# Six position bias buffers instead of three, constant tables as one transfer and whole-tile state stores in a hybrid decoder layer on eight Trainium2 cores

## The chip, the cores and the metric

The kernel runs on the 8 cores of one Trainium2 chip. Each core runs the same program on its own tokens, and no core sends anything to another. Time is device microseconds (us) of the slowest core. The engines are TensorE (PE in the rows, PEld for its weight loads), VectorE (DVE), ScalarE (ACT), GpSimd (POOL) and SyncE (SP), which here does little but issue DMAs.

## The reference

One step of a decoder layer for a prompt of 1024 tokens and for 8 decode sequences of 8 new tokens each. With `d = 1024`:

```python
h = rmsnorm(x, g_pre_mix);  z = h @ w_in          # 1024 -> 7 groups of 512: rq rk rv rg aq ak av
# 8 retention heads: rotary q, k; chunks of 128, decaying state S
o = (q k^T * decay) v + (q S) * cross_decay;      S_new = S * g^C + sum(k v * k_decay)
ro = groupnorm(o) * g_ret * silu(rg)
# 8 attention heads: dilated windows (128,1) (512,4) (2048,16), T5 relative-position bias,
# the three softmaxes merged by their denominators
s = q k^T + bias[bucket(distance)];   masked outside the window
mix = concat(ro, ao) @ w_out;         x = x + rmsnorm(mix, g_post_mix)
f = silu(h gate) * (h up) @ w_down    # h = rmsnorm(x, g_pre_ffn), width 2816
y = x + rmsnorm(f, g_post_ffn)        # also out: final states, new keys and values, shifted caches
```

## The kernel before, in words

Each core owns 128 prompt tokens and one decode sequence. For retention and attention it also needs keys and values of the whole window, so it projects all 1024 window tokens (8 tiles of 128) and its 8 sample tokens through the weights of rk and rv (and most of ak, av). These "split" groups are computed as three fp32r products (high by high, low by high, high by low: L1358 for the first two tiles, L1413 for the rest). For that, `high(t)` on ScalarE (L827) rounds tile t into `h_hi`, and `low(t)` on GpSimd (L733) makes the rest `h_lo` from tile 2 on. The groups of own tokens alone (rq, rg, aq) multiply `x_mine` by a weight tile `w_two` (L1386).

Every engine has one instruction order, written out by hand, and waits on semaphores. There is no scheduler. SP issues nearly all DMAs, in one order, so a wait in it holds back every transfer behind it. Weights pass in 22 units through a ring of 6 slots (`load_piece(n)`, L563); units 0 to 3 are rk, 4 to 7 rv, 8 and 9 rq, 16 on ak and av. Window tiles pass through 3 buffers `x_in` (`load_x(t)`, L570): from tile 3 on a load waits until ScalarE has squared tile t-3 for its norm (L819) and its low part is made.

The order of stages on TensorE: rk for tiles 0 to 7, rv, rq, rg and aq, ak with the retention products between, av with the prompt's attention scores between (L1516 scores, L1562 transposes, L1543 decode bias), decode attention, output projection, FFN (L1687, L1699).

The position bias of a head is a Toeplitz matrix. The core computes 8 rows of values into `row`, stores them to a scratch tensor `tab` in DRAM (L628) and reads each head's 128 x 704 matrix back with a stride of one element (`load_bias`, L648, two transfers a head). GpSimd adds the padding mask `pad` (L792), VectorE adds scores and bias into `S_sb` (L1219) and counts `E_ready`. There are three bias buffers, so head h waits in SP's order for `E_ready` of head h-3.

`dist_s_in` (L666, 1.6 MB) is the pattern for the decode bias. Three engines convert it; VectorE's share (L1245) stands in its order ahead of `h_left` (L548), a copy that frees a transpose bank for TensorE.

Of the kernel before, what the change touches and what calls it, by code (L numbers as in the profile page):

```python
# [114 lines left out]
def shape_constants(core):  # L115
# [36 lines left out]
    c["c_pad"] = np.where(tokens[FIRST_KEY:] < 0, NEG, 0.0).astype(np.float32)  # L152
# [6 lines left out]
    c["c_logs"] = np.repeat(LOGS[:, None], NH, 1)  # L159
# [4 lines left out]
    "y": (128, KT, NT), "state_p": (128, NPAIR, HD), "state_s": (128, NPAIR, HD),  # L164
    "k_prompt": (128, NPAIR, OWN), "v_prompt": (OWN, WID),
    "ks_sample": (L - DEC_T, WID), "k_new": (128, NPAIR, DEC_T), "vs_sample": (L, WID),
}

# [36 lines left out]
def hymba_layer(nc, A):  # L205
# [39 lines left out]
    ident, flip, ones = (mem.new(n, [128, 128]) for n in ("ident", "flip", "ones"))  # L245
    mask = mem.new("mask", [128, 2, NT])
# [4 lines left out]
    ROPE = mem.region(4 * (PT + 1) * 3 * HD // 2)  # L251
    rope = mem.at("rope", [128, PT + 1, 3, HD // 2], ROPE)
    gain_v = mem.new("gain_v", [128, PT + 1, NH])
    grown = mem.new("grown", [128, 2, NPAIR])
    mhalf_eps = mem.new("mhalf_eps", [128, NH + 1])
    mhalf, eps = mhalf_eps[:, 0:NH], mhalf_eps[:, NH:NH + 1]
    g_pre_mix, g_post_mix, g_pre_ffn, g_post_ffn = (
        mem.new(n, [128, KT]) for n in ("g_pre_mix_t", "g_post_mix_t", "g_pre_ffn_t", "g_post_ffn_t"))
    g_row = mem.new("g_row", [128, WID])
# [36 lines left out]
    bias = [mem.at(f"bias{i}", [128, NKEY], FREE + i * 4 * NKEY) for i in range(3)]  # L296
# [53 lines left out]
    g_landed, ident_landed = map(sem, ("g_landed", "ident_landed"))  # L350
# [7 lines left out]
    pad_landed, bias_landed, bias_ready = sem("pad_landed"), sems("bias_landed", 3), sem("bias_ready")  # L358
# [191 lines left out]
    with nc.Block() as block:  # L550

        @block.sync
        def _(sp):
# [43 lines left out]
            sp.dma_start(ident[:, :], A["c_ident"]).then_inc(ident_landed, 16)  # L597
            for dst, src in ((rope[:, :, :, :], "c_rope"), (gain_v[:, :, :], "c_gain_v"),
                             (grown[:, :, :], "c_grown"), (mask[:, :, :], "c_mask"), (flip[:, :], "c_flip"),
                             (g_post_mix[:, :], "g_post_mix"), (g_pre_ffn[:, :], "g_pre_ffn"), (g_post_ffn[:, :], "g_post_ffn"),  # L600
                             (g_row[:, :], None)):
                src = A["g_ret"].partition_broadcast(128) if src is None else A[src]
                sp.dma_start(dst, src).then_inc(tabs_landed, 16)  # L603
            sp.wait_ge(one_set, 2)
            for r in range(2):
                sp.dma_start(diagonal(S_dec, r), A["state_ret"].rearrange("(p r) d e -> r d p e", r=2)[r]).then_inc(state_landed, 16)
# [9 lines left out]
            sp.dma_start(turn_q[:, :, :, :], A["c_turn"]).then_inc(mine_landed, 16)  # L616
            def rest_of(cache):
                return A[cache][REST:L, :].rearrange("(g x) c -> g (x c)", x=16)[:, WIDE * WID:].rearrange("g (x c) -> g x c", x=4)

            tab_on_its_way = False  # L620
            for n in range(RING_W, UNITS):
                load_piece(n)
                if n in COPY_AFTER:
                    for _ in range(8):
                        copy_window()
                    if not tab_on_its_way:
                        sp.wait_ge(row_ready, 3)
                        sp.dma_start(tab, row[:, :]).then_inc(tab_stored, 16)  # L628
                        tab_on_its_way = True
                if n == unit_of(AK, 3):  # L630
                    sp.wait_ge(own_out, 1)
                    sp.dma_start(pad[:, :], A["c_pad"].partition_broadcast(128)).then_inc(pad_landed, 16)
                if n == UNITS - 3:
# [5 lines left out]
                    for i in range(PER_T):  # L639
                        sp.dma_start(rel3[i * ROWS:i * ROWS + N_BUCKETS, :], A["rel_bias"]).then_inc(rel3_landed, 16)  # L640
                        sp.dma_start(rel3[i * ROWS + N_BUCKETS:i * ROWS + ROWS, :], A["c_logs"]).then_inc(rel3_landed, 16)
                    sp.dma_start(whose[:, :], A["c_whose"]).then_inc(rel3_landed, 16)

            def load_bias(h):
                if h >= 3:
                    sp.wait_ge(E_ready, h - 2)
                for at, n, cols in ((EVEN_W, OTHER_KEYS, slice(0, OTHER_KEYS)), (0, SEQ // 2, slice(OTHER_KEYS, NKEY))):
                    sp.dma_start(bias[h % 3][:, cols], bass.AP(tensor=tab.tensor, offset=h * TABW + at, ap=[[1, 128], [1, n]])).then_inc(bias_landed[h % 3], 16)  # L648


# [1120 lines left out]
```

## Time and profile before

| | |
|---|---|
| median of 3 runs (lowest, highest) | 404.29 us (404.09, 405.76) |
| profiled execution | 405.46 us |
| its span on the slowest core (core 2) | 403.7 us, so 1.76 us lie around it |
| spans of cores 0 to 7 | 402.0, 401.3, 403.7, 401.9, 401.6, 401.4, 401.3, 401.5 us |
| busy on core 2 | TensorE 385.5, VectorE 147.1, ScalarE 93.1, GpSimd 68.9 us |

The span runs from a core's first to its last instruction. Rows are of core 2 unless a row names another. Idle time of an engine stands in square brackets with what ended it. An issue of a DMA on SP (SPq) is an instruction too; its transfer lands later. The number in a buffer's name is left out.

### The profile page before, as it was taken

What the parts mean: (1) busy time and instruction counts of PE and PEld (TensorE: products, weight loads), DVE (VectorE), ACT (ScalarE), POOL (GpSimd) and SP (SyncE); (2) the same over time, 40 slices, a digit from 0 to 9 for tenths busy, and PEclk for the clock granted to TensorE, in tenths of its full rate; (3) what the DMA queues carried; (4) which work ended last, traced back from release to release, by engine and by line L of the source; (5) the groups of instructions that cost most, each with busy time, mean ns of one, the idle gap of its engine ahead of it and who ended that gap; (6) DMA issues with size and microseconds to landing.
All of it is one profiled execution on the core that took longest, in us unless ns stands there. A gap on an engine that the chain in (4) does not pass through costs nothing.

```text
span 403.7 us, 6637 instructions; the slowest of 8 cores (401.3 to 403.7 us)
## 1 busy us (share of the span) xinstructions
PE 385.5 (95%) x2830; PEld 341.8 (85%) x2830; DVE 147.1 (36%) x314; ACT 93.1 (23%) x183; POOL 68.9 (17%) x61
## 2 busy tenths in 40 slices
PE   4998999999999999999989999989999999999992
PEld 3777886777879999989757779989999999999992
DVE  0749798710213562642524232036212212200004
ACT  2737313000000432001156233436000000021110
POOL 1039835500002100123416100000000000000002
PEclk9799999999999999999999999999999999999998
DMA  6985306998019879983995536999999999927001
GB/s 176 267 223 189 115 1 165 210 163 190 7 60 304 299 178 161 165 225 110 181 207 141 192 151 198 320 332 340 342 337 345 337 322 320 355 78 263 2 0 55
DMA packets 24223, 80.99 MB, mean 201 GB/s; under 512 B 7518, under 2 KB 11742, under 8 KB 19865
## 3 DMA queue, kind: packets, MB, share of 16 engines
q1 hardware_dynamic: 24050, 80.44, 70.0%
q8 instruction: 22, 0.36, 0.4%
q10 hardware_dynamic: 144, 0.14, 0.1%
q14 instruction: 7, 0.06, 0.1%
HBM read 79.14 MB, written 9.76 MB: 220 GB/s over the span
## 4 chain that ended last, share of the span: by engine, by line
PE 83%; SPq 5%; DMA 4%; ACT 3%; DVE 3%; POOL 1%; issue 1%
PE psum L1413 36%; PE psum L1687 19%; PE psum L1699 10%; PE psum L1629 4%; DMA w_raw<-w_in 2%; SPq L603 2%; DMA x_in<-x_win 2%; PE psum L1386 2%; PE psum L1562 2%; PE psum L1516 1%; PE psum L1529 1%; PE psum L1482 1%; PE psum L1431 1%; PE psum L1543 1%; PE psum L1342 1%; ACT w_hi L844 1%
## 5 line engine op out<-in xcount | busy, mean ns | idle before, releaser
L1687 PE MATMUL psum<-h,gu 128*128 128x136 f32 x704 | 82.2, 280 | 1.1 <-ACT h L967 1.1
L1687 PEld LDWEIGHTS psum<-h,gu 128*128 128x128 f32 x704 | 81.8, 190 | 1.4 <-issue 1.3
L1413 PE MATMUL psum<-w_hi,h_hi 128*128 128x512 f32 x160 | 66.3, 414 | 1.3 <-POOL h_lo L733 1.3
L1413 PE MATMUL psum<-w_hi,h_lo 128*128 128x512 f32 x160 | 63.2, 395 | 0.0
L1413 PE MATMUL psum<-w_lo,h_hi 128*128 128x512 f32 x160 | 63.0, 394 | 0.0
L1699 PE MATMUL psum<-f_t,wd 128*128 128x136 f32 x352 | 40.9, 279 | 0.0
L1699 PEld LDWEIGHTS psum<-f_t,wd 128*128 128x128 f32 x352 | 40.8, 190 | 0.0
L844 ACT ACTIVATE w_hi<-w_raw,g_pre_mix_t 128x512 fp32r<-128x512 f32 x32 | 20.9, 714 | 80.9 <-DMA w_raw<-w_in 80.9
L1413 PEld LDWEIGHTS psum<-w_hi,h_hi 128*128 128x128 f32 x160 | 30.1, 188 | 8.7 <-POOL h_lo L733 1.8
L1413 PEld LDWEIGHTS psum<-w_hi,h_lo 128*128 128x128 f32 x160 | 30.0, 188 | 7.1
L1413 PEld LDWEIGHTS psum<-w_lo,h_hi 128*128 128x128 f32 x160 | 30.2, 189 | 5.6
L806 POOL TENSOR_TENSOR yg<-yg,rb 128x272 f32<-128x272 f32 x1 | 1.3, 1296 | 171.7 <-DVE rb L1277 171.7
L1037 DVE SCALAR_TENSOR_TENSOR w_lo<-w_raw,g_pre_mix_t,w_hi 128x512 fp32r<-128x512 f32 x32 | 24.3, 812 | 13.6 <-ACT w_hi L844 13.6
L1313 DVE TENSOR_TENSOR gate<-psum,rb 128x136 f32<-128x136 f32 x22 | 6.6, 299 | 52.4 <-PE psum L1687 52.3
L1386 PE MATMUL psum<-x_mine,w_two 128*128 128x136 f32 x192 | 22.7, 280 | 0.0
L978 ACT ACTIVATE s_t<-gate 128x136 f32<-128x136 f32 x22 | 7.0, 316 | 67.7 <-DVE gate L1313 67.7
L1386 PEld LDWEIGHTS psum<-x_mine,w_two 128*128 128x128 f32 x192 | 22.4, 190 | 0.0
L1413 PE MATMUL psum<-h_hi,w_hi 128*128 128x356 f32 x64 | 21.4, 334 | 0.0
L1413 PE MATMUL psum<-h_lo,w_hi 128*128 128x356 f32 x64 | 20.8, 325 | 0.0
L1413 PE MATMUL psum<-h_hi,w_lo 128*128 128x356 f32 x64 | 20.8, 325 | 0.0
L993 DVE TENSOR_REDUCE ssum<-squares 128x128 f32<-128x1024 f32 (+1 forms) x9 | 16.2, 1804 | 6.0 <-ACT squares L819 6.0
L1111 DVE TENSOR_TENSOR rv<-psum,gain_v 128x512 f32<-128x512 f32 x8 | 5.5, 690 | 35.2 <-PE psum L1413 35.2
(213 smaller groups left out, 480.4 us busy)
## 6 DMA issues: line engine op xcount, KB each, us to landing
gu<-w_gu SPq DMA_DIRECT2D x22, 1024.0 KB, 19.7
wd<-w_down SPq DMA_DIRECT2D x8, 1408.0 KB, 25.0
w_raw<-w_in SPq DMA_DIRECT2D x15, 512.0 KB, 6.3
w_two<-w_in SPq DMA_DIRECT2D x6, 1024.0 KB, 10.1
wo<-w_out SPq DMA_DIRECT2D x8, 512.0 KB, 10.5
ks_sample<-cache_k SPq DMA_DIRECT2D x8, 510.0 KB, 20.9
vs_sample<-cache_v SPq DMA_DIRECT2D x8, 510.0 KB, 17.9
x_in<-x_win SPq DMA_DIRECT2D x7, 512.0 KB, 6.7
```

The source lines that it names most:

```text
L603: sp.dma_start(dst, src).then_inc(tabs_landed, 16)
L844: act.activation(w_hi[unit % RING_W][:, k, :], w_raw[unit % RING_W][:, k, :], ACT.Copy, scale=g_pre_mix[:, K:K + 1]).then_inc(w_hi_ready, 1)
L978: act.activation(s_t[n % 2][:, :], gate3[:, :], ACT.Silu).then_inc(silu_ready, 1)
L993: dve.tensor_reduce(ssum[t % 2][:, 0:n], squares[:, :, 0:n].rearrange("p k n -> p n k"), AXX, ALU.add).then_inc(sum_ready, 1)
L1037: dve.scalar_tensor_tensor(w_lo[slot][:, k, :], w_raw[slot][:, k, :], g_pre_mix[:, K:K + 1], w_hi[slot][:, k, :].bitcast(F32), ALU.mult, A ...
L1313: dve.tensor_tensor(gate3[:, :], gate_up_bank(0, n)[:, 0:NT], rb3[:, :], ALU.mult).then_inc(gate_scaled, 1)
L1386: mm = pe.matmul(z[:, NT * c:NT * c + NT], w_two[slot][:, quarter % 2, k, pair(2 * t + c)], x_mine[:, 2 * quarter + k, :], start=(quarter, ...
L1413: mm = pe.matmul(out, x, w, start=(k, m) == (0, 0), stop=(k, m) == (KT - 1, len(terms) - 1))
L1562: mm = pe.transpose(dst[0:src.shape[1], rows * m:rows * m + rows], src, ident[0:rows, 0:rows])
L1629: mm = pe.matmul(y_bank(d)[:, 0:NT], wo[:, d, k, :], mixT[:, k, :], start=(k == 0), stop=(k == KT - 1))
L1687: mm = pe.matmul(gate_up_bank(i, n)[:, 0:NT], gu[n % len(gu)][:, i, k, :], h2[:, k, :], start=(k == 0), stop=(k == KT - 1))
L1699: mm = pe.matmul(y_bank(d)[:, 0:NT], wd[d % len(wd)][:, k, :], f_t[:, k, :], start=(k == 0), stop=(k == FT - 1))
```

## The change

- **Constant tables.** Ten loads (`ident`, `rope`, `gain_v`, `grown`, `mask`, `flip`, three norm gains, `g_row`) become one, `tables`, 128 rows of 2008 floats (1.03 MB), laid out on the host. Names of the ten are now slices of it. All that waited for them waits for that one transfer.
- **SP's start.** The loads of `S_dec`, `rel` and `dist_in`, which stood ahead of the fourth window tile's load, now stand behind later tiles; `rel` is one load instead of two.
- **Bias buffers.** Six instead of three. Buffers 0 to 2 lie where the work space of `row` was, and are loaded right behind the store of `tab`, in the rq stage: SP waits there for that store. GpSimd pads them right after `rqT`, ahead of the group norm. Buffers 3 to 5 are loaded where 0 to 2 were.
- **Stores.** `state_p` and `state_s` are stored as whole 128 x 512 tiles (one transfer each; four of 64-float rows before). `k_prompt` and `k_new` are one store.
- **Further on.** The loads of bias 3 and 4, with their waits, stood ahead of `dist_s_in` and are gone from there. `pad` is read as 128 full rows instead of one row broadcast. `rel3` takes 3 loads instead of 6. `xres`, the residual, waits for the last head's `E_ready` instead of `tab_stored`.

```diff
-    bias = [mem.at(f"bias{i}", [128, NKEY], FREE + i * 4 * NKEY) for i in range(3)]
+    bias = [mem.at(f"bias{i}", [128, NKEY], at + i % 3 * 4 * NKEY) for i, at in enumerate(3 * [ZS] + 3 * [FREE])]
...
             load_x(2)
-            sp.dma_start(ident[:, :], A["c_ident"]).then_inc(ident_landed, 16)
-            for dst, src in ((rope[:, :, :, :], "c_rope"), (gain_v[:, :, :], "c_gain_v"),
...
-                sp.dma_start(dst, src).then_inc(tabs_landed, 16)
-            sp.wait_ge(one_set, 2)
-            for r in range(2):
-                sp.dma_start(diagonal(S_dec, r), ...).then_inc(state_landed, 16)
-            sp.dma_start(rel[0:N_BUCKETS, :], A["rel_bias"]).then_inc(rel_landed, 16)
-            sp.dma_start(rel[N_BUCKETS:ROWS, :], A["c_logs"]).then_inc(rel_landed, 16)
-            sp.dma_start(dist_in[:, :], A["c_dist_p"]).then_inc(rel_landed, 16)
+            sp.dma_start(tables[:, :], A["tables"]).then_inc(tabs_landed, 16)
             for t in range(3, PT + 1):
                 load_x(t)
...
+                if t == 5:
+                    sp.dma_start(rel[:, :], A["rel_rows"]).then_inc(rel_landed, 16)
+                    sp.dma_start(dist_in[:, :], A["c_dist_p"]).then_inc(rel_landed, 16)
...
+            def load_bias(h):
+                if h >= len(bias):
+                    sp.wait_ge(E_ready, h - len(bias) + 1)
+                for at, n, cols in ((EVEN_W, OTHER_KEYS, slice(0, OTHER_KEYS)), (0, SEQ // 2, slice(OTHER_KEYS, NKEY))):
+                    sp.dma_start(bias[h % len(bias)][:, cols], ...).then_inc(bias_landed[h % len(bias)], 16)
...
                         sp.dma_start(tab, row[:, :]).then_inc(tab_stored, 16)
+                        sp.wait_ge(tab_stored, 16)
+                        for h in range(3):
+                            load_bias(h)
...
-                for r in range(2):
-                    sp.dma_start(A[out][HD * r:HD * r + HD], diagonal(S, r)).then_inc(state_stored, 16)
-            load_bias(3)
+                sp.dma_start(A[out], S[:, :, :]).then_inc(state_stored, 16)
             sp.wait_ge(mixr_ready, 2)
-            sp.wait_ge(state_stored, 64)
-            load_bias(4)
+            sp.wait_ge(state_stored, 32)
             sp.dma_start(dist_s_in[:, :, :], A["c_dist_s"]).then_inc(ds_landed, 16)
...
-            sp.wait_ge(tab_stored, 16)
+            sp.wait_ge(E_ready, NH)
             sp.dma_start(xres[:, :, :], A["x_mine"]).then_inc(xres_landed, 16)
...
+            pool.wait_ge(pad_landed, 16)
+            for h in range(3):
+                add_padding(h)
             for i, (rows, o) in enumerate(((128, oc), (DEC_T, oc_s))):
                 pool.wait_ge(gn_var, i + 1)
...
-            pool.wait_ge(pad_landed, 16)
-            for h in range(NH):
+            for h in range(3, NH):
```

The orders of TensorE, VectorE and ScalarE are as before; SP's and GpSimd's differ. First SP's start, from the load of the third window tile (`x_in_121`; the last row is the load of the fourth, window tile number 3) before:

```order
L570 DMA x_in_121<-x_win 128x1024
L597 DMA ident<-c_ident 128x128
L603 DMA rope<-c_rope 128x864
...
L603 DMA g_row<-g_ret 128x512
L606 DMA S_dec<-state_ret 64x4x64 [waits one_set]
L606 DMA S_dec<-state_ret 64x4x64
L607 DMA rel<-rel_bias 32x8
L608 DMA rel<-c_logs 3x8
L609 DMA dist_in<-c_dist_p 35x960
L570 DMA x_in_119<-x_win 128x1024 [waits first_lo,squared]
```

The same place now, from the third window tile (`x_in_112`) on:

```order
L576 DMA x_in_112<-x_win 128x1024
L603 DMA tables<-tables 128x2008
L576 DMA x_in_110<-x_win 128x1024 [waits first_lo,squared]
L576 DMA x_in_111<-x_win 128x1024 [waits first_lo,squared]
L569 DMA w_raw_67<-w_in 128x1024
L569 DMA w_raw_68<-w_in 128x1024
L576 DMA x_in_112<-x_win 128x1024 [waits lo_ready,squared]
L610 DMA rel<-rel_rows 35x8
L611 DMA dist_in<-c_dist_p 35x960
```

Fifteen issues stood between the third and the fourth window tile's loads; one stands there now.

Second, SP in the rq stage, where `w_two_71` and `w_two_72` are the two weight units of rq (8 and 9), before:

```order
L563 DMA w_two_71<-w_in 128x2x1024 [waits w_used]
L583 DMA ks_sample<-cache_k 16x8160 x8
L628 DMA tab_scratch<-row 8x960 [waits row_ready]
L563 DMA w_two_72<-w_in 128x2x1024 [waits z_done]
L563 DMA w_two_73<-w_in 128x2x1024 [waits w_used]
```

The same place now:

```order
L569 DMA w_two_71<-w_in 128x2x1024 [waits w_used]
L589 DMA ks_sample<-cache_k 16x8160 x8
L634 DMA tab_scratch<-row 8x960 [waits row_ready]
L624 DMA bias_131<-tab_scratch 128x192 [waits tab_stored]
L624 DMA bias_131<-tab_scratch 128x512
L624 DMA bias_132<-tab_scratch 128x192
...
L624 DMA bias_133<-tab_scratch 128x512
L569 DMA w_two_72<-w_in 128x2x1024 [waits z_done]
```

A wait for the store and six loads now stand ahead of rq's second unit.

Third, SP between the stores of the states and the load of the decode pattern, before:

```order
L660 DMA state_s<-S_dec 256x1x64 [waits state_ready]
L660 DMA state_s<-S_dec 256x1x64
L648 DMA bias_140<-tab_scratch 128x192 [waits E_ready]
L648 DMA bias_140<-tab_scratch 128x512
L648 DMA bias_141<-tab_scratch 128x192 [waits E_ready,state_stored,mixr_ready]
L648 DMA bias_141<-tab_scratch 128x512
L666 DMA dist_s_in<-c_dist_s 105x3864
```

The same place now:

```order
L656 DMA k_mine<-akT 512x1x136 [waits ak_out]
L659 DMA state_p<-S_own 128x512 [waits state_ready]
L659 DMA state_s<-S_dec 128x512 [waits state_ready]
L663 DMA dist_s_in<-c_dist_s 105x3864 [waits state_stored,mixr_ready]
L666 DMA vs_sample<-zs_av 8x512 [waits zs_scaled]
```

The two heads' bias loads and their waits for `E_ready` no longer stand ahead of `dist_s_in`; the wait for the stored states stays.

## Rows read from the trace of the kernel before

**Rows 1.** The profile's page: busy time by engine and the chain that ended last.

```profile
PE 385.5 (95%) x2830; PEld 341.8 (85%) x2830; DVE 147.1 (36%) x314; ACT 93.1 (23%) x183; POOL 68.9 (17%) x61
...
PE 83%; SPq 5%; DMA 4%; ACT 3%; DVE 3%; POOL 1%; issue 1%
```

**Rows 2.** What TensorE waited for on core 2: total, times, longest.

```profile
PE psum L1413 <- POOL h_lo L733: 1.3, 1, 1.3
```

**Rows 3.** SP's timeline: start, length, line, transfer, issues in a row.

```profile
7.33 0.65 SPq L603 DMA_DIRECT2D rope<-c_rope  x1
...
16.22 1.44 SPq L606 DMA_DIRECT2D S_dec<-state_ret  x2
...
20.20 3.43 SPq L570 DMA_DIRECT2D x_in<-x_win  x2
```

**Rows 4.** Timeline of the same stretch, engines that make window tiles 0, 2, 3.

```profile
17.05 1.04 ACT L819 ACTIVATE squares<-x_in 128x1024 f32<-128x1024 f32 x1
...
19.64 1.05 ACT L827 CAST h_hi<-x_in 128x1024 fp32r<-128x1024 f32 x1 [0.33 <-DMA x_in<-x_win]
20.84 2.40 POOL L733 TENSOR_TENSOR h_lo<-x_in,h_hi 128x1024 fp32r<-128x1024 f32 x1 [18.39 <-ACT h_hi L827]
24.39 0.39 PE L1413 MATMUL psum<-w_hi,h_hi 128*128 128x512 f32 x1
28.12 1.05 ACT L827 CAST h_hi<-x_in 128x1024 fp32r<-128x1024 f32 x1 [4.87 <-DMA x_in<-x_win]
29.25 2.38 POOL L733 TENSOR_TENSOR h_lo<-x_in,h_hi 128x1024 fp32r<-128x1024 f32 x1 [3.30 <-ACT h_hi L827]
31.68 0.49 PE L1413 MATMUL psum<-w_hi,h_hi 128*128 128x512 f32 x1 [1.32 <-POOL h_lo L733]
```

**Rows 5.** Stretches: length, each engine's busy time, clock, DMA share, GB/s.

```profile
15.00:20.00 5.00, 5.00 (x22) 4.00 (x21) 3.30 (x5) 3.87 (x6) 0.00 (x0) 0.92 1.04 292
20.00:25.00 5.00, 5.00 (x24) 4.12 (x23) 3.81 (x3) 1.76 (x2) 2.40 (x1) 1.00 0.84 183
...
104.00:116.00 12.00, 12.00 (x80) 9.39 (x79) 2.30 (x6) 0.00 (x0) 0.00 (x0) 1.00 0.00 0
```

**Rows 6.** What TensorE waited for on core 0, the core with the next longest span.

```profile
core 0 of [0, 1, 2, 3, 4, 5, 6, 7], span 402.0 us
...
PE psum L1562 <- DVE h_left L548: 0.5, 1, 0.5
```

**Rows 7.** Core 4's timeline: the decode pattern's load, and what waits for it.

```profile
198.10 0.45 SPq L666 DMA_DIRECT2D dist_s_in<-c_dist_s  x1
...
213.02 0.83 DVE L1245 CAST dist_s<-dist_s_in 105x1288 fp32r<-105x1288 f32 x1 [4.29 <-DMA dist_s_in<-c_dist_s]
...
214.37 0.55 PE L1562 MATMUL psum<-ident,S_sb 128*128 128x128 f32 x3 [1.33 <-DVE h_left L548]
```

**Rows 8.** Timeline of core 2: the store of `tab`, rq's units and products.

```profile
75.31 0.31 SPq L628 DMA_DIRECT2D tab_scratch<-row  x1
75.67 45.89 SPq L563 DMA_DIRECT2D w_two<-w_in  x5
...
121.63 10.58 PE L1386 MATMUL psum<-x_mine,w_two 128*128 128x136 f32 x89
```

**Rows 9.** DMA issues between 75.5 and 80 us: KB each, median us to landing.

```profile
w_two<-w_in SPq DMA_DIRECT2D x1, 1024.0 KB, 26.3
```

**Rows 10.** The paddings and their waits: duration min, median, max, first and last start.

```profile
L792 POOL TENSOR_TENSOR bias<-bias,pad x8: 1687/1708/1720, 195.7 to 224.7; 128x704 f32<-128x704 f32 x8
```

**Rows 11.** Timeline of VectorE and TensorE: a slowed group, and the products' reader.

```profile
48.27 4.90 DVE L1037 SCALAR_TENSOR_TENSOR w_lo<-w_raw,g_pre_mix_t,w_hi 128x512 fp32r<-128x512 f32 x4
...
142.37 2.74 DVE L1037 SCALAR_TENSOR_TENSOR w_lo<-w_raw,g_pre_mix_t,w_hi 128x512 fp32r<-128x512 f32 x4 [1.34 <-ACT w_hi L844]
...
148.63 1.28 DVE L1127 TENSOR_TENSOR inT_mate<-psum,mask 128x512 f32<-128x512 f32 x2
155.97 0.33 PE L1482 MATMUL psum<-rv,inT 128*128 128x64 f32 x2
```

More of the change, by code:

```diff
@@ L151, in shape_constants @@
     c["c_dist_p"] = pattern_rows(np.concatenate([even, odd]))
-    c["c_pad"] = np.where(tokens[FIRST_KEY:] < 0, NEG, 0.0).astype(np.float32)
+    c["c_pad"] = np.tile(np.where(tokens[FIRST_KEY:] < 0, NEG, 0.0).astype(np.float32), (128, 1))
     rows = np.concatenate([cache_rows(), L + np.arange(DEC_T)])
@@ L250, in hymba_layer, with table @@
     hs = mem.new("hs", [128, KT, 72], F32R)
[L251 to L255, printed above, removed]
+    sizes = [int(np.prod(shape)) for _, shape in TABLES]
+    ROPE = mem.region(4 * sum(sizes))
+    tables = mem.at("tables", [128, sum(sizes)], ROPE)
+    def table(i):
+        flat, shape = tables[:, sum(sizes[:i]):sum(sizes[:i + 1])], TABLES[i][1]
+        if len(shape) == 1:
+            return flat
+        if len(shape) == 2:
+            return flat.rearrange("p (a b) -> p a b", a=shape[0])
+        return flat.rearrange("p (a b c) -> p a b c", a=shape[0], b=shape[1])
+    rope, gain_v, grown, g_post_mix, g_pre_ffn, g_post_ffn, g_row, mask, ident, flip = (table(i) for i in range(len(TABLES)))
+    mhalf_eps, g_pre_mix = mem.new("mhalf_eps", [128, NH + 1]), mem.new("g_pre_mix_t", [128, KT])
     mhalf, eps = mhalf_eps[:, 0:NH], mhalf_eps[:, NH:NH + 1]
-    g_pre_mix, g_post_mix, g_pre_ffn, g_post_ffn = (
-        mem.new(n, [128, KT]) for n in ("g_pre_mix_t", "g_post_mix_t", "g_pre_ffn_t", "g_post_ffn_t"))
-    g_row = mem.new("g_row", [128, WID])
     V_AT = mem.next
@@ L614, in _ @@
                         load_piece(n)
+                if t == 5:
+                    sp.dma_start(rel[:, :], A["rel_rows"]).then_inc(rel_landed, 16)
+                    sp.dma_start(dist_in[:, :], A["c_dist_p"]).then_inc(rel_landed, 16)
             sp.dma_start(x_mine[:, :, :], A["x_mine"]).then_inc(mine_landed, 16)
             sp.dma_start(turn_q[:, :, :, :], A["c_turn"]).then_inc(mine_landed, 16)
+            sp.wait_ge(one_set, 2)
+            for r in range(2):
+                sp.dma_start(diagonal(S_dec, r), A["state_ret"].rearrange("(p r) d e -> r d p e", r=2)[r]).then_inc(state_landed, 16)
             def rest_of(cache):
                 return A[cache][REST:L, :].rearrange("(g x) c -> g (x c)", x=16)[:, WIDE * WID:].rearrange("g (x c) -> g x c", x=4)
+            def load_bias(h):
+                if h >= len(bias):
+                    sp.wait_ge(E_ready, h - len(bias) + 1)
+                for at, n, cols in ((EVEN_W, OTHER_KEYS, slice(0, OTHER_KEYS)), (0, SEQ // 2, slice(OTHER_KEYS, NKEY))):
+                    sp.dma_start(bias[h % len(bias)][:, cols], bass.AP(tensor=tab.tensor, offset=h * TABW + at, ap=[[1, 128], [1, n]])).then_inc(bias_landed[h % len(bias)], 16)
             tab_on_its_way = False
@@ L778, in _, with add_padding @@
             pool.tensor_tensor(rqT[:, :, :], spun[:, :, :], swung[:, :, :], ALU.add).then_inc(rqT_ready, 1)
+            def add_padding(h):
+                i = h % len(bias)
+                pool.wait_ge(bias_landed[i], 32 * (h // len(bias) + 1))
+                pool.tensor_tensor(bias[i][:, :], bias[i][:, :], pad[:, :], ALU.add).then_inc(bias_ready, 1)
+            pool.wait_ge(pad_landed, 16)
+            for h in range(3):
+                add_padding(h)
             for i, (rows, o) in enumerate(((128, oc), (DEC_T, oc_s))):
@@ L1712, in layouts @@
         "w_down": a["w_down"][0].reshape(FT, 128, KT, 128).transpose(2, 1, 0, 3),
-        "g_ret": a["g_ret"][0].reshape(WID), "rel_bias": a["rel_bias"],
+        "rel_rows": np.concatenate([a["rel_bias"], np.repeat(LOGS[:, None], NH, 1)]),
     }
-    for g in ("g_pre_mix", "g_post_mix", "g_pre_ffn", "g_post_ffn"):
-        shared[g] = a[g][0].reshape(KT, 128).T
+    shared["g_pre_mix"] = a["g_pre_mix"][0].reshape(KT, 128).T
     shared = {n: np.ascontiguousarray(x) for n, x in shared.items()}
@@ L1734, in layouts @@
         }
-        maps.append({**shared, **{n: np.ascontiguousarray(x) for n, x in own.items()}, **shape_constants(c)})
+        made = shape_constants(c)
+        of_table = {**made, **{n: a[n][0].reshape(KT, 128).T for n in ("g_post_mix", "g_pre_ffn", "g_post_ffn")},
+                    "g_row": np.tile(a["g_ret"][0].reshape(1, WID), (128, 1))}
+        own["tables"] = np.concatenate([of_table[n].reshape(128, -1) for n, _ in TABLES], 1)
+        made = {n: x for n, x in made.items() if n not in dict(TABLES)}
+        maps.append({**shared, **{n: np.ascontiguousarray(x) for n, x in own.items()}, **made})
     return maps
@@ L1751 @@
     tokens = lambda y: y.transpose(2, 1, 0).reshape(-1, D_MODEL)
-    state = lambda s: s.reshape(2, HD, NPAIR, HD).transpose(2, 0, 1, 3).reshape(NH, HD, HD)
+    state = lambda s: np.stack([s[HD * r:HD * r + HD, p, HD * r:HD * r + HD] for p in range(NPAIR) for r in range(2)])
     keys = lambda k: k.reshape(2, HD, NPAIR, -1).transpose(3, 2, 0, 1).reshape(-1, NH, HD)
```

60 lines of the change are left out of this document (22 added, 38 removed).

## Prediction

> **What bounds the kernel now.** I read the page first, for the engine that sets the time. TensorE is busy 385.5 of the 403.7 us span of core 2, and carries 83% of the chain that ended last [rows 1]. So only what makes TensorE wait, and not what makes it work, can be changed by an edit that leaves its instructions alone, as this one does. The sum of all such waits, with the start and the end, is 403.7 - 385.5 = 18.2 us.
>
> Second comes the view of waits, for which of these an edited step lies ahead of. On core 2, the slowest, one row answers: TensorE waits 1.3 us in L1413 for `h_lo` [rows 2]. The timelines say why. ScalarE has squared tile 0 at 17.05 + 1.04 = 18.09 us, which is what the load of window tile 3 waits for [rows 4], but SP is still issuing constants: its issues run from `rope` at 7.33 us through `S_dec` at 16.22 us, and only at 20.20 us does it issue that load [rows 3]. Tile 2 landed by 19.64 us; tile 3 lands at 28.12 us, 8.5 us later, and then come ScalarE's rounding (to 29.17 us), GpSimd's rest (29.25 to 31.63 us) and TensorE at 31.68 us, which had been free for 1.32 us, since 30.36 us [rows 4]. To keep it busy, tile 3 must land 1.32 us earlier, by 26.8 us.
>
> Third, the same view on the core with the next longest span. Core 0, at 402.0 us, has no row for that wait; it has one of 0.5 us in L1562 for `h_left` [rows 6]. Core 4 shows its cause: the decode pattern is issued at 198.10 us, VectorE stands 4.29 us until it lands at 213.02 us, the copy queued behind it there is late, and TensorE's transposes wait 1.33 us [rows 7].
>
> **The change, part by part.** *Start.* Fifteen issues between tiles 2 and 3 become one, so SP reaches the load of tile 3 before the squares are done, and the load goes out at about 18.2 us instead of 20.20 us: 2.0 us earlier. What must move after tile 2 lands, at worst, is all of `tables` (1.03 MB) and tile 3 (0.52 MB), 1.55 MB. The bounds are the two stretches around: at 292 GB/s that takes 5.3 us, so tile 3 lands at 24.9 us; at 183 GB/s it takes 8.5 us, and tile 3 lands at 28.1 us, as before [rows 5]. I take nearer the first, 25 to 26 us, because the slow stretch is the one in which SP issued small transfers (`rel`, `dist_in`, the 256-byte rows of `S_dec`), and these are moved away. That is before the 26.8 us needed, so the whole 1.32 us goes; at the slow end none does. The next late thing would be tile 4, whose load is unchanged: it waits for the squares of tile 1, not for SP. The three loads that move behind it are covered: the first result that needs `rel` and `dist_in` is the store of `tab` at 75.31 us [rows 8], and `S_dec` is first used in the retention behind that.
>
> The single transfer can also do harm: tile 2, issued just before, shares the queue with 1.03 MB at once rather than with pieces. Its low part is done at 20.84 + 2.40 = 23.24 us and TensorE takes it at 24.39 us [rows 4], so 1.15 us of delay costs nothing. The quarter of a megabyte that used to be issued late (`g_row`, at the end of the ten) takes 0.9 us at 292 GB/s [rows 5], less than that. I put this at nothing.
>
> *Bias 0 to 2 early.* On SP, a wait for the store of `tab` and six issues now stand ahead of rq's second weight unit and everything behind. The store is issued at 75.31 us and the unit at 75.67 us [rows 8], behind eight copies of the old cache; the unit lands 26.3 us later, at 102.0 us [rows 9]. The store is between nothing and that: at most 102 us. Six issues at 0.72 us (two take 1.44 us, [rows 3]) end at 106.3 us, so the unit is issued then. It is read when rq's first unit is through: rows of 89 products take 10.58 us from 121.63 us, a unit has 32 of them, so at 121.63 + 32 x 10.58 / 89 = 125.4 us [rows 8]. The room is 19.1 us. If the landing takes 26.3 us again, TensorE waits 7.2 us; if the queue is empty, much less than the room. The queue moves nothing at all from 104 to 116 us [rows 5], so the copies are over, and I take no cost. What is queued behind the unit on SP are weights of units whose slots come free later than this, and the same emptiness covers them.
>
> *Paddings early.* GpSimd's three move to behind `pad`'s landing and take 3 x 1.71 = 5.1 us [rows 10], in a stretch in which it had no work; with `pad` issued in the ak stage I expect them from about 142 us. Their old place was hidden as well, since the first transposes wait for ScalarE and not for the bias. VectorE is what they could disturb. In that stretch it makes `w_lo` (142.37 us, 2.74 us for four) and `inT`, ready at 149.91 us; TensorE reads that at 155.97 us [rows 11], a room of 6.06 us. That GpSimd slows it is seen at 48.27 us, where the same four take 4.90 us beside GpSimd's work, 2.16 us more [rows 11]. Bounds: nothing, and all 5.1 us added; both lie within 6.06 us, so no cost.
>
> The Trainium skill (SBUF — State Buffer, section "Who interferes with whom") says that a VectorE instruction with two SBUF inputs contends with a GpSimd instruction that reads SBUF, and that the loser blocks fully for the whole instruction. The slowed four at 48.27 us agree with it [rows 11]. By the rule the move could cost VectorE all three paddings, by the row some 2 us; the sum is the same by both, as the room takes either.
>
> *Stores and the decode pattern.* Four bias issues, two waits for `E_ready` and three issues of stores no longer stand ahead of `dist_s_in`; the wait for the stored states stays. Seven issues at 0.72 us are 5.0 us at most [rows 3]; the least is nothing, should the stores themselves be what is waited for. I take 2 to 3 us, as a state store is one transfer of longer rows now. Either removes core 0's 0.5 us [rows 6] and core 4's 1.33 us [rows 7], of which core 2 has none. The later `xres` is covered by the output projection, whose weights SP issues behind it as before. Fewer `rel3` loads, `pad` in full rows and the joint key store lie beside TensorE's work in queues with room, at nothing; if that room were gone they would cost a fraction of an issue each.
>
> *Sum.* The profiled execution is 405.46 us for a span of 403.7 us. Without the 1.32 us core 2 ends at 402.4 us, and core 0, without 0.5 us, at 401.5 us, so core 2 still sets the time: 405.46 - 1.3 = 404.1 us. That execution is 1.2 us above the median of 404.29 us, so a part of the 1.3 us may be of that execution alone: the typical slowest core may start with less of a wait. I take two thirds of it, 0.9 us, and forecast 404.29 - 0.9 = **403.4 us**. A measurement of this kernel tells about 0.5%, 2.0 us, from no change: faster is below 402.3 us, slower above 406.3 us.
>
> **The rivals.** *Hidden.* Tile 3 still lands at 28 us, since the bytes ahead of it are the same and the queue, not SP, sets it: for this speaks a DMA share of 1.04 and 0.84 in that stretch, against it the rates of 292 and 183 GB/s at those shares [rows 5]. Time 404.3 us.
>
> *More comes back.* The runs' slowest core has both waits, 1.32 us [rows 4] and up to 1.33 us [rows 7]: 404.29 - 2.65 = 401.6 us. For it: both are of the same queue, on every core by turns. Against: no core of this execution shows both in full, and 2.65 us is a seventh of all of TensorE's idle time.
>
> *Slower: rq starves.* SP's wait for the store of `tab` makes rq's second unit late. It decides when the unit lands after 125.4 us, that is when it takes over 19.1 us from an issue at 106.3 us. At the 26.3 us of before [rows 9] it is 7.2 us late: 403.4 + 7.2 = 410.6 us. For it: that landing. Against: it was measured behind eight copies, and the queue is empty afterwards [rows 5].
>
> *Paddings block VectorE.* By the rows, one more slowed group of 2.16 us on top of the 5.1 us makes `inT` 7.3 us late against a room of 6.06 us [rows 10, 11]: 1.2 us, so 403.4 + 1.2 = 404.6 us. Against it: the paddings have to meet every VectorE instruction at its worst. The Trainium skill's rule on the shared port (same page and section) is what it rests on besides.
>
> **How the numbers follow.** Forecast 0.58; hidden 0.17; more comes back 0.15; rq starves 0.05; paddings 0.05. The range for 8 in 10 takes the forecast, the hidden case and the near part of the larger gain: 401.6 to 405.0 us, where the upper end is the hidden case with the scatter of the runs shown. Faster by over 0.5%: the larger gain and the tail of the forecast, 0.18. Slower: rq starves, and a little of the unnamed, 0.06. Within 0.5%: 0.76.
>
> **What would show it.** In the trace after: the load of tile 3 issued at some 18.2 us and landing before 26.8 us, with no wait of L1413 for `h_lo`; the store of `tab` confirmed by 102 us, rq's second unit landing before 125 us and L1386 without a wait; paddings near 142 us and L1482 without a wait; `dist_s_in` 2 to 3 us earlier and no wait of L1562 for `h_left` on any core. The prediction is wrong if tile 2 starts later than 24.4 us for want of its load, if SP stands at `tab_stored` beyond 106 us, or if a wait of TensorE appears that none of these steps names.

## The result and the profile after

The changed kernel takes 409.9 us (median of 6 runs, 407.8 to 411.6) against 405.0 us for the kernel before: ratio 1.010, 95% interval 1.006 to 1.014. It is slower, where 403.4 us and a range up to 405.0 us were forecast. Here and in the comparisons below, runs in which the cores of one die had a lower granted clock throughout than the others are left out.

First the spans of the profiled execution by core:

```profile
core 0: 407.1 us, clock 0.986
core 1: 403.5 us, clock 0.991
core 2: 405.7 us, clock 0.983
core 3: 408.1 us, clock 0.980
core 4: 400.6 us, clock 0.988
core 5: 399.9 us, clock 0.990
core 6: 406.1 us, clock 0.988
core 7: 400.8 us, clock 0.994
```

Before, seven cores lay between 401.3 and 402.0 us. Now three lie below that and four some 4 to 6 us above it, the slowest at the lowest mean clock, 0.980. So a loss strikes some cores and not others, and in the other runs it strikes different ones. (The three fast cores show no gain by themselves: in other runs of the kernel before, cores came down to 398.0 us.) The page of the slowest, core 3, has a new name in the chain that ended last:

```profile
PE 90%; DVE 5%; ACT 2%; DMA 1%; issue 0%; SPq 0%; ACTq 0%
PE psum L1412 37%; PE psum L1686 19%; PE psum L1698 10%; PE psum L1385 5%; PE psum L1628 4%; PE psum L1357 3%; DVE dist_s L1244 2%; PE psum L1515 2%; PE psum L1561 2%; DMA w_raw<-w_in 1%; PE psum L1528 1%; PE psum L1481 1%; PE psum L1430 1%
```

SP's issues are gone from the chain [rows 1], and the conversion of the decode pattern by VectorE, `dist_s`, stands in it with 2% of the span, 8 us. The view of waits on that core says the same from TensorE's side:

```profile
core 3 of [0, 1, 2, 3, 4, 5, 6, 7], span 408.1 us
...
PE psum L1561 <- DVE h_left L554: 4.1, 1, 4.1
```

The wait for `h_lo` [rows 2] is gone on all cores. The wait for `h_left` [rows 6], which was to vanish, is 2.2 to 4.1 us on cores 0, 1, 2, 3 and 6, 1.0 us on core 7, and absent on 4 and 5 alone. The timeline of core 3 at that place, GpSimd, VectorE and TensorE:

```profile
208.82 1.26 POOL L797 CAST dist_s<-dist_s_in 105x1288 fp32r<-105x1288 f32 x1 [13.43 <-DMA dist_s_in<-c_dist_s]
210.04 6.63 POOL L780 TENSOR_TENSOR bias<-bias,pad 128x704 f32<-128x704 f32 x4
...
209.36 7.99 DVE L1244 CAST dist_s<-dist_s_in 105x1288 fp32r<-105x1288 f32 x1
217.28 0.54 DVE L554 COPY h_left<-psum 128x384 f32<-128x384 f32 x1
...
217.88 0.90 PE L1561 MATMUL psum<-tables,S_sb 128*128 128x128 f32 x3 [4.12 <-DVE h_left L554]
```

The pattern is not late: it landed at 208.8 us, before VectorE came to it. But VectorE's conversion of 105 x 1288 numbers takes 7.99 us instead of 0.83 [rows 7]. It ends at 217.35 us, 0.68 us after the end of GpSimd's four paddings (216.67 us). Core 4, which lost nothing, has a gap in that run:

```profile
206.40 1.26 POOL L797 CAST dist_s<-dist_s_in 105x1288 fp32r<-105x1288 f32 x1 [11.78 <-DMA dist_s_in<-c_dist_s]
207.62 3.38 POOL L780 TENSOR_TENSOR bias<-bias,pad 128x704 f32<-128x704 f32 x2
211.65 3.36 POOL L780 TENSOR_TENSOR bias<-bias,pad 128x704 f32<-128x704 f32 x2 [0.65 <-DMA bias<-tab_scratch]
...
209.18 2.51 DVE L1244 CAST dist_s<-dist_s_in 105x1288 fp32r<-105x1288 f32 x1
```

There GpSimd's second padding ends at 211.00 us, it waits for a transfer until 211.65 us, and VectorE's conversion ends at 211.69 us: it went through in the gap. Before, core 4's two engines both stood waiting for the pattern, and VectorE came first by 0.03 us, with one padding behind GpSimd's conversion:

```profile
213.05 1.92 POOL L798 CAST dist_s<-dist_s_in 105x1288 fp32r<-105x1288 f32 x1 [8.68 <-DMA dist_s_in<-c_dist_s]
214.93 1.68 POOL L792 TENSOR_TENSOR bias<-bias,pad 128x704 f32<-128x704 f32 x1
```

There it is GpSimd's conversion that is stretched, to 1.92 us from the 1.26 us that it takes in the changed kernel. A long run of paddings alone does no harm: on cores 2, 5 and 6 before, three followed GpSimd's conversion without a gap. What differs is who comes first: VectorE's conversion, started 0.03 us before GpSimd's, took 0.83 us on all eight cores.

The wait of 4.1 us is not the whole loss. TensorE's work behind it, on core 3 and then on core 4 (eight score products, then the first decode bias product):

```profile
219.99 2.72 PE L1515 MATMUL psum<-akT,aqT 64*128 64x512 f32 x8
224.09 0.50 PE L1542 MATMUL psum<-dist_s,rel_t_hi 105*128 105x512 f32 x1
```

```profile
214.52 1.45 PE L1515 MATMUL psum<-akT,aqT 64*128 64x512 f32 x8
216.71 0.40 PE L1542 MATMUL psum<-dist_s,rel_t_hi 105*128 105x512 f32 x1
```

Core 3 is 224.09 - 216.71 = 7.4 us behind, nearly all of the 7.5 us between the two spans; 0.2 us of that it was behind already before the wait. The stretches of core 3 (length, busy time of the engines, granted clock, DMA share, GB/s) show where the rest comes from:

```profile
212.00:216.00 4.00, 1.76 (x10) 1.10 (x8) 4.00 (x1) 1.17 (x2) 4.00 (x3) 1.00 0.26 86
216.00:220.00 4.00, 2.12 (x8) 1.38 (x8) 2.38 (x3) 0.00 (x0) 0.67 (x1) 0.68 0.00 0
220.00:224.00 4.00, 4.00 (x12) 2.34 (x12) 1.24 (x3) 0.31 (x1) 0.00 (x0) 0.50 0.00 0
224.00:228.00 4.00, 4.00 (x18) 3.21 (x17) 0.59 (x3) 2.12 (x5) 0.00 (x0) 0.96 0.00 0
```

After the standstill the granted clock is 0.68 and then 0.50, the 1.2 GHz level, until some 224 us; the eight products take 2.72 us instead of 1.45. On core 4 the clock is 1.00 throughout these stretches. So of the 7.4 us some 4.1 are the wait and some 3 the slow clock behind it. Not every wait is followed by this: behind core 7's 1.0 us the clock stays at 1.00, behind core 1's 2.2 us it is 0.88 and then 0.69 in stretches of 4 us.

The start did what was forecast of its transfers. On core 3, SP's load of window tile 3, ScalarE's rounding of it and GpSimd's low part of it:

```profile
16.61 5.47 SPq L576 DMA_DIRECT2D x_in<-x_win  x2
...
21.64 1.03 ACT L826 CAST h_hi<-x_in 128x1024 fp32r<-128x1024 f32 x1
...
24.46 2.40 POOL L729 TENSOR_TENSOR h_lo<-x_in,h_hi 128x1024 fp32r<-128x1024 f32 x1
```

The load goes out at 16.61 us (20.20 before, [rows 3]) and has landed when ScalarE is free for it at 21.64 us (28.12 before, [rows 4]). And the rq stage and the early paddings are hidden. SP on core 3, then GpSimd, VectorE and TensorE on core 2:

```profile
71.32 0.31 SPq L634 DMA_DIRECT2D tab_scratch<-row  x1
93.94 2.69 SPq L624 DMA_DIRECT2D bias<-tab_scratch  x6
96.68 20.86 SPq L569 DMA_DIRECT2D w_two<-w_in  x5
```

```profile
138.29 5.87 POOL L780 TENSOR_TENSOR bias<-bias,pad 128x704 f32<-128x704 f32 x3 [7.98 <-DMA pad<-c_pad]
...
137.62 7.09 DVE L1036 SCALAR_TENSOR_TENSOR w_lo<-w_raw,g_pre_mix_t,w_hi 128x512 fp32r<-128x512 f32 x4 [1.34 <-ACT w_hi L843]
...
147.25 1.28 DVE L1126 TENSOR_TENSOR inT_mate<-psum,tables 128x512 f32<-128x512 f32 x2
...
151.45 0.33 PE L1481 MATMUL psum<-rv,inT 128*128 128x64 f32 x2
```

SP stands 22.3 us for the store of `tab`, and nobody waits for it. VectorE's `w_lo` takes 7.09 us instead of 2.74 [rows 11], and `inT` is still ready 2.9 us before TensorE reads it.

### The profile page after: what moved, and what is told of

Its sections match the earlier page's. It is cut to its first block, busy times and chain, and to the rows that moved or that the text cites. A ratio compares the mean times of both kernels' runs of the same rounds, so it can differ in the third digit from the quotient of the medians.

```text
span 408.1 us, 6621 instructions; the slowest of 8 cores (399.9 to 408.1 us)
## 1 busy us (share of the span) xinstructions
PE 389.2 (95%) x2830; PEld 344.4 (84%) x2830; DVE 157.6 (39%) x314; ACT 93.3 (23%) x183; POOL 68.9 (17%) x61
## 4 chain that ended last, share of the span: by engine, by line
PE 90%; DVE 5%; ACT 2%; DMA 1%; issue 0%; SPq 0%; ACTq 0%
PE psum L1412 37%; PE psum L1686 19%; PE psum L1698 10%; PE psum L1385 5%; PE psum L1628 4%; PE psum L1357 3%; DVE dist_s L1244 2%; PE psum L1515 2%; PE psum L1561 2%; DMA w_raw<-w_in 1%; PE psum L1528 1%; PE psum L1481 1%; PE psum L1430 1%; PE psum L1542 1%; PE psum L1341 1%; PE psum L1645 1%
## 5 line engine op out<-in xcount | busy, mean ns | idle before, releaser
L1036 DVE SCALAR_TENSOR_TENSOR w_lo<-w_raw,g_pre_mix_t,w_hi 128x512 fp32r<-128x512 f32 x32 | 27.3, 904 | 12.3 <-ACT w_hi L843 12.3
L1110 DVE TENSOR_TENSOR rv<-psum,tables 128x512 f32<-128x512 f32 x8 | 5.5, 690 | 35.1 <-PE psum L1412 35.1
```

Source lines behind the costliest of these rows:

```text
L1036: dve.scalar_tensor_tensor(w_lo[slot][:, k, :], w_raw[slot][:, k, :], g_pre_mix[:, K:K + 1], w_hi[slot][:, k, :].bitcast(F32), ALU.mult, A ...
```

## The experiments

The theory (A): VectorE's conversion, a copy from on-chip memory to on-chip memory, and GpSimd's work exclude each other; whoever comes second waits, and four paddings that follow each other without a gap keep VectorE out for all of them. The rivals: (B) TensorE's slow clock is a cause of its own; (C) the transfers that write memory at that time slow VectorE; or the start or the stores cost the time. The ratio is against the kernel before on the same chip, whose median was 404.6 to 405.0 us.

| kernel | median us | ratio, 95% interval |
|---|---|---|
| own wait for VectorE | 403.7 | 0.995 (0.993 to 0.998) |
| three paddings ahead | 403.7 | 0.997 (0.995 to 0.999) |
| VectorE's share on ScalarE | 403.6 | 0.996 (0.995 to 0.998) |
| VectorE's share by a reduction | 403.6 | 0.996 (0.993 to 0.999) |
| run of five | 410.8 | 1.015 (1.012 to 1.018) |
| three buffers | 405.4 | 1.000 (0.998 to 1.003) |
| three ahead, old start | 403.6 | 0.999 (0.996 to 1.001) |
| reduction, again | 404.0 | 0.997 (0.995 to 1.000) |
| reduction, old start | 403.6 | 0.995 (0.991 to 0.999) |
| reduction, paddings late | 403.7 | 0.995 (0.993 to 0.998) |
| reduction, three ahead | 403.4 | 0.997 (0.994 to 1.000) |

**GpSimd waits for VectorE's conversion.** The paddings are as many and as long, only later, and all transfers are the same. This kernel ran after the next two, whose times its expectation names.

```diff
                     pool.tensor_copy(dist_s[:, ROUND_ON_POOL, :], ...).then_inc(ds_ready, 1)
+                    pool.wait_ge(ds_on_dve, 1)
...
-                    dve.tensor_copy(dist_s[:, g, :], dist_s_in[:, g, :]).then_inc(ds_ready, 1)
+                    dve.tensor_copy(dist_s[:, g, :], dist_s_in[:, g, :]).then_inc(ds_on_dve, 1)
...
-                    pe.wait_ge(ds_ready, 3)
+                    pe.wait_ge(ds_ready, 2)
+                    pe.wait_ge(ds_on_dve, 1)
```

> The changed kernel, with a semaphore of its own for VectorE's conversion of the decode pattern, on which GpSimd waits after its own conversion, before it pads biases 4 to 7. Transfers, buffers and computation are the same, and GpSimd's run of four paddings is as long, only later. Theory A, the run shuts VectorE's conversion out: the conversion takes 0.83 to 1.5 us on every core instead of up to 8.0, the wait for h_left goes, and the median comes to 402 to 404 us, as in the two kernels that parted run and conversion in other ways (403.6 and 403.7 us). Rival C, transfers that write memory at that time slow VectorE: the conversion stays at 5 to 8 us and the time at 408 to 411 us, since all transfers are as they were. Rival B, the lower clock of TensorE there is a cause of its own: 2 us or more of it stay, 405 us or more.

Measured 403.7 us. Core 3, GpSimd and VectorE:

```profile
207.02 1.26 POOL L798 CAST dist_s<-dist_s_in 105x1288 fp32r<-105x1288 f32 x1 [13.18 <-DMA dist_s_in<-c_dist_s]
209.73 6.67 POOL L781 TENSOR_TENSOR bias<-bias,pad 128x704 f32<-128x704 f32 x4 [1.45 <-DVE dist_s L1246]
...
208.82 0.83 DVE L1246 CAST dist_s<-dist_s_in 105x1288 fp32r<-105x1288 f32 x1
```

The conversion takes 0.83 to 0.91 us on all eight cores, and no core waits for `h_left`. Between 212 and 228 us the clock of the two cores looked at, 3 and 6, is 1.00. Rival C falls, as the transfers are what they were, and B, as the slow clock goes with the wait. The changed kernel's own trace speaks against C as well: on core 2 the DMA share is 0.00 from 212 us on, and the conversion there lasts until 216.25 us.

**Three paddings ahead.** In GpSimd's order, biases 3 to 5, which are loaded together, are padded before the pattern is converted:

```diff
             for h in range(3, NH):
-                if h == 4:
+                if h == 6:
                     pool.wait_ge(ds_landed, 16)
```

> The changed kernel, with GpSimd padding biases 3, 4 and 5, which are loaded together, before it converts its share of the decode pattern; two paddings instead of four stand behind the conversion. Theory A: VectorE is shut out for two paddings at most, 3.4 us instead of 6.7, so where its conversion took 7 to 8 us it takes some 4, the wait for h_left falls from 3.4 to 4.1 us to under 1 us, and the median comes to 402 to 404 us. Rivals B and C: VectorE's conversion or the clock do not follow the length of GpSimd's run; 408 to 411 us.

Measured 403.7 us. Better than the theory's "some 4 us": the conversion takes 0.83 to 0.94 us. Core 6:

```profile
208.17 1.27 POOL L797 CAST dist_s<-dist_s_in 105x1288 fp32r<-105x1288 f32 x1 [9.69 <-DMA dist_s_in<-c_dist_s]
212.90 3.33 POOL L780 TENSOR_TENSOR bias<-bias,pad 128x704 f32<-128x704 f32 x2 [3.46 <-DMA bias<-tab_scratch]
...
209.18 0.94 DVE L1244 CAST dist_s<-dist_s_in 105x1288 fp32r<-105x1288 f32 x1
```

Biases 6 and 7 have not landed when GpSimd is through, so it stands 3.46 us, and VectorE comes in there. So this kernel shows that the loss goes when the long run goes, but not how it follows the run's length. Where VectorE met only the end of GpSimd's conversion it lost 0.1 us.

**VectorE's share on ScalarE.**

```diff
-    ROUND_ON_ACT, ROUND_ON_DVE, ROUND_ON_POOL = {(3, 3): 0}, {(3, 1): 1}, 2
+    ROUND_ON_ACT, ROUND_ON_DVE, ROUND_ON_POOL = {(3, 3): 0, (3, 5): 1}, {}, 2
```

> The changed kernel, with VectorE's share of the decode pattern converted by ScalarE, two steps later; GpSimd's run of four paddings stays as it is. Theory A: with no two-byte-wide copy from memory to memory on VectorE beside the run, nothing of VectorE stretches to 5 us or more, the wait for h_left goes, and the median comes to 401 to 404 us (ScalarE's 1.26 us may be seen). If it is GpSimd's run that harms by itself (TensorE, its clock, the scores), the time stays at 408 to 411 us with VectorE's conversion gone.

Measured 403.6 us, without a wait for `h_left` on any core, though GpSimd's run of four lies where it lay (6.65 to 6.74 us). With that one instruction moved, the run costs no time that could be measured. (The expectation calls the copy two-byte-wide; its numbers have four bytes.)

**VectorE's share by a reduction** over an axis of length one, an instruction with the same operands:

```diff
-                    dve.tensor_copy(dist_s[:, g, :], dist_s_in[:, g, :]).then_inc(ds_ready, 1)
+                        dve.tensor_reduce(dist_s[:, g, :], dist_s_in[:, g, :].unsqueeze(2), AXX, ALU.add).then_inc(ds_ready, 1)
```

> The changed kernel, with VectorE's share of the decode pattern copied by a reduction over an axis of length one: the same operands, another instruction, which took 2.0 us for 1024 elements at the start of the kernel. GpSimd's run is untouched. The Trainium skill (SBUF - State Buffer, section Who interferes with whom) says that a copy or cast from memory to memory can take a mode in which it needs the port shared with GpSimd, and that a reduction never does on this chip. Theory A in that form: the instruction takes 1.4 to 2.6 us whether or not GpSimd's run lies beside it, no wait for h_left over 0.5 us, median 402 to 404 us. If GpSimd shuts out any instruction of VectorE, it stretches to 5 us or more, as the cast did, and the time stays at 408 to 411 us.

Measured 403.6 us. Core 3:

```profile
208.78 6.70 POOL L780 TENSOR_TENSOR bias<-bias,pad 128x704 f32<-128x704 f32 x4
...
209.31 1.49 DVE L1245 TENSOR_REDUCE dist_s<-dist_s_in 105x1288 fp32r<-105x1288 f32 x1
```

It lies wholly beside GpSimd's run and takes 1.49 us, the same on all eight cores. Alone it is slower than the cast (0.83 us); beside the run it is five times faster. So it is not VectorE as a whole that is shut out but certain instructions, of which this kind of copy is one and `w_lo`, above, another. That agrees with the Trainium skill (SBUF — State Buffer, section "Who interferes with whom"): a copy or cast from memory to memory may use the port pair that VectorE shares with GpSimd, as an exclusive lock, and a reduction on this chip never does.

**Run of five.** One GpSimd instruction more in the run, into a buffer no longer read:

```diff
                 add_padding(h)
+                if h == 5:
+                    pool.wait_ge(E_ready, 3)
+                    pool.tensor_tensor(bias[2][:, :], pad[:, :], pad[:, :], ALU.add).then_inc(extra, 1)
```

> The changed kernel with one GpSimd instruction more, of a padding's size, in the midst of the run of four behind its conversion; it writes a bias buffer that is no longer read, and no result depends on it. Theory A: where VectorE's conversion meets the run, it ends one padding later, 1.7 us; the longest wait for h_left goes from 4.1 to about 5.8 us, and the median from 409.9 to 411 to 413 us. If the length of the run does not matter (another cause at that place), conversion, wait and time stay within 0.5 us of the changed kernel's.

Measured 410.8 us, just under the 411 to 413 us expected; the instruction takes 1.36 us, less than a padding. The times alone would not tell this kernel from the changed one (407.8 to 411.6 us), but the trace does. Core 6, the end of GpSimd's run, VectorE and TensorE:

```profile
216.14 3.28 POOL L781 TENSOR_TENSOR bias<-bias,pad 128x704 f32<-128x704 f32 x2
...
210.71 9.40 DVE L1248 CAST dist_s<-dist_s_in 105x1288 fp32r<-105x1288 f32 x1
...
220.63 0.90 PE L1565 MATMUL psum<-tables,S_sb 128*128 128x128 f32 x3 [5.55 <-DVE h_left L555]
```

The run ends at 219.42 us, the conversion at 220.11 us, 0.69 us later, and so it is on all eight cores, as on the five worst ones of the changed kernel. The longest wait grows from 4.1 to 5.5 us, about the length of the instruction, and all eight cores wait, 3.3 us at least.

**Three buffers.** The start and the stores of the change, with the biases as before:

```diff
-    bias = [mem.at(f"bias{i}", [128, NKEY], at + i % 3 * 4 * NKEY) for i, at in enumerate(3 * [ZS] + 3 * [FREE])]
+    bias = [mem.at(f"bias{i}", [128, NKEY], FREE + i * 4 * NKEY) for i in range(3)]
...
+            load_bias(3)
             sp.wait_ge(mixr_ready, 2)
             sp.wait_ge(state_stored, 32)
+            load_bias(4)
             sp.dma_start(dist_s_in[:, :, :], A["c_dist_s"]).then_inc(ds_landed, 16)
```

> The changed kernel with the bias buffers undone: three buffers, loaded and padded where the kernel before does it, the loads of biases 3 and 4 ahead of the decode pattern again; the start, the tables and the stores stay as changed. Theory A: without four loaded biases waiting, GpSimd's run behind its conversion is one or two paddings long and VectorE's conversion starts with GpSimd's, so no core waits over 1.5 us for h_left; with the start of the change the median comes to 402 to 404 us, below the kernel before. If the start or the stores make the kernel slow, it stays at 408 us or more.

Measured 405.4 us, ratio 1.000: the loss is gone, but also the gain, against the expectation's 402 to 404 us, and two cores wait longer for `h_left` than its 1.5 us. Core 2, the slowest, VectorE and the row of TensorE's waits:

```profile
213.57 0.83 DVE L1243 CAST dist_s<-dist_s_in 105x1288 fp32r<-105x1288 f32 x1 [5.30 <-DMA dist_s_in<-c_dist_s]
```

```profile
PE psum L1560 <- DVE h_left L554: 2.3, 1, 2.3
```

Here the pattern itself is late again, as before [rows 7], and VectorE's conversion takes its 0.83 us. The two cores with these waits, 1 and 2, are the slowest of the eight (403.3 and 403.8 us; the others 400.5 to 401.6 us), and the clock behind the waits falls to 0.77 and 0.64 in stretches of 4 us.

**The start and the early paddings, without the obstacle.** The old start (ten loads of constants, `S_dec`, `rel` and `dist_in` ahead of the fourth tile) was put back into the kernel with three paddings ahead and into the one with the reduction; the paddings of biases 0 to 2 went back to their old place; and both remedies were combined. The edits:

```diff
-            sp.dma_start(tables[:, :], A["tables"]).then_inc(tabs_landed, 16)
+            for i in (8, 0, 1, 2, 7, 9, 3, 4, 5, 6):
+                cols = slice(sum(sizes[:i]), sum(sizes[:i + 1]))
+                sp.dma_start(tables[:, cols], A["tables"][:, cols]).then_inc(tabs_landed, 16)
+            sp.wait_ge(one_set, 2)
...
-            pool.wait_ge(pad_landed, 16)
-            for h in range(3):
-                add_padding(h)
...
-            for h in range(3, NH):
+            pool.wait_ge(pad_landed, 16)
+            for h in range(NH):
```

Three ahead, old start:

> The kernel with three paddings ahead of the conversion (403.7 us), with the start undone: ten loads of constants, and S_dec, rel and dist_in ahead of the fourth window tile again. If the start is worth what the prediction gave it, 0.9 to 1.3 us, TensorE waits again up to 1.3 us for h_lo in the first split tiles on some cores, and the median comes to 404.3 to 405.5 us. If it is worth nothing, within 0.4 us of 403.7 us.

Reduction, again:

> The changed kernel with VectorE's share copied by a reduction, once more, as the base for the three beside it on one chip: 403 to 404 us.

Reduction, old start:

> The base with the start undone (ten loads of constants, S_dec, rel and dist_in ahead of the fourth window tile). If the start is worth the 0.9 to 1.3 us of the prediction, 404.4 to 405 us, with waits of TensorE for h_lo on some cores; if the slowest core of a run is seldom one that had this wait, within 0.5 us of the base.

Reduction, paddings late:

> The base with the paddings of biases 0 to 2 back in their old place behind the group norm; they are loaded early as in the change. The prediction costed the move at nothing: within 0.5 us of the base, no wait of TensorE for inT or for the bias in either. If the early paddings held up VectorE's w_lo beside them for more than its room, this one is 1 us faster.

Reduction, three ahead:

> The base with biases 3 to 5 padded ahead of GpSimd's conversion, both remedies at once. As either alone already removes the wait for h_left, nothing is left for the second: within 0.5 us of the base, below the kernel before.

All five lie between 403.4 and 404.0 us, and their intervals overlap. With the old start TensorE does wait again for `h_lo`, 1.0 and 0.5 us on two cores of one kernel and 0.3 us on two of the other, but the medians do not show it. Nor does the new start remove that wait for certain: in the run of five, which has it, core 7 waits 0.6 us for `h_lo`. The 404.3 us or more that the prediction's term for the start would give is not reached: what the start is worth cannot be told from nothing here. The early paddings make no difference that the times show, as forecast, although they do hold VectorE up: four `w_lo` take 4.16 to 7.04 us beside them (reduction, again) and 2.7 to 2.8 us on every core when they come late.

## Why the prediction was wrong

*Start.* Right as a mechanism, and the landing was earlier than the 25 to 26 us forecast. Its term of 0.9 us is mis-sized: the kernels with the old start measured 403.6 us, those with the new one 403.7 and 404.0 us. The profiled execution had happened to have its longest such wait on its slowest core. Core 6 waited 1.0 us for `h_lo` in it and was still among the fastest, at 401.3 us; and core 2 also had the longest wait for its first weights (`w_hi`), 4.6 us against 1.8 to 4.1 us on the others, which the prediction does not name.

*Bias 0 to 2 early on SP.* Right: the store was confirmed at 93.94 us, below the bound of 102 us, the unit was issued at 96.68 us, and no product waited.

*Paddings early.* Right: `w_lo` lost up to 7.09 - 2.74 = 4.35 us, inside the bounds of 0 and 5.1, and the room held. It is nearer to all three paddings, 5.1 us, than to the 2.16 us of the row.

*Stores and the decode pattern.* **This is the step that failed.** It said that an earlier `dist_s_in` "removes core 0's 0.5 us" and core 4's 1.33 us. The pattern did come earlier: it landed at 205.4 to 209.1 us on the eight cores, 210.5 to 214.7 us before. That is 5.3 us in the median, and not the 2 to 3 us forecast. SP issues the load 2.2 us earlier (median 197.4 us, 199.6 before), which is the forecast; the rest lies between issue and landing, where 12.8 us became 9.6 us. The prediction counted issues and left out what the two heads' bias loads ahead of the pattern cost in the queue; with them back ahead of it, in the kernel with three buffers, it is 13.7 us. Core 4 has the load issued at 198.10 us before and landed at 213.02 us [rows 7]; now it landed at 206.40 us and was issued here:

```profile
197.37 0.37 SPq L663 DMA_DIRECT2D dist_s_in<-c_dist_s  x1
```

But I did not ask who reaches it first. While it was the last to come, both engines were released together and VectorE's 0.83 us came first. The trace of the kernel before had the margin: VectorE stood waiting for the pattern 1.8 to 4.3 us on seven cores and not at all on core 3, so even the 2 to 3 us of the forecast would have used it up on some. Now the pattern lies there before VectorE is through with its scores; GpSimd starts on it 0.4 to 2.8 us earlier, and behind its conversion stand paddings 4 to 7, whose biases the three new buffers let SP load ahead. So two parts of the change meet: the buffers keep the run without a gap, and the early pattern lets it begin first. The prediction has a price for paddings 0 to 2 alone and none for 4 to 7. In place of a gain of 0.5 to 1.3 us on some cores there came a conversion of up to 7.99 us, a wait of up to 4.1 us and, with the clock behind it, a loss of some 7 us on core 3. The chance of a slower kernel, 0.06, came from another mechanism, the starving of rq.

The rival "paddings block VectorE" named the right mechanism, but at 142 us, where there were 6 us of room, with 1.2 us as its price. The same rule had to be asked at every place where GpSimd's work moves, at 209 us too. There the room is what VectorE has between its conversion and `h_left`: on core 3 of the kernel with the wait, 211.53 - 209.65 = 1.9 us against a run of 6.7 us. It also missed that TensorE's slow clock behind the wait adds some 3 us to the 4.1 us on core 3.

With the obstacle removed, in four ways, the kernel measures 403.6 to 403.7 us, 0.3 to 0.5% below the kernel before. That this is close to the 403.4 us forecast is luck, as the sum took its gain from the start, which gives none that can be measured. It comes with the buffers and the earlier pattern: three buffers, with the new start, give 405.4 us on the chip on which two of the four give 403.6 and 403.7 us, and the two slowest cores of that kernel are those that wait longest for `h_left`. Buffers and pattern were not tried apart, and the stores are the same in all these kernels, so what each gives by itself is not shown.

## What to carry to other kernels

When a buffer or an early load lets work run ahead, list for each engine what can now run back to back, and where its neighbour with which it shares access to memory has a short copy whose result is waited for. If two engines wait for the same transfer, an earlier landing can turn their order round. A wait of some 2 us or more on TensorE, as seen here, has to be priced with the slow clock behind it.

## What the runs showed of the hardware that was not expected

VectorE's copy of 105 x 1288 numbers, started 0.4 to 2.8 us after GpSimd, was kept out not for one GpSimd instruction, as the prediction quotes, but in most cases for as many as followed without a gap: up to 9.40 us for a conversion and five more. A gap of 0.65 us let it in. It is not always the end of the run, as core 7 of the changed kernel shows:

```profile
208.94 7.23 POOL L780 TENSOR_TENSOR bias<-bias,pad 128x704 f32<-128x704 f32 x4
...
208.08 4.92 DVE L1244 CAST dist_s<-dist_s_in 105x1288 fp32r<-105x1288 f32 x1
```

There VectorE came through after 4.92 us, while the run went on until 216.17 us; it was let in between the second padding and the third, which took 2.25 us instead of 1.7. Core 4 of the kernel with three ahead and the old start has the same between its last two paddings, with a conversion of 2.26 us. What decides this was not tried. The reduction as a copy took 1.49 us beside GpSimd's run and, in the kernel with both remedies, almost clear of it.
